# Modulation conditions as 128-column stationary tiles, and a bias table's store moved into layer 0's MLP

### Which function is being tuned?

```python
def first_block(...):
    for i in range(DEPTH):                                # DEPTH = 2
        sh1, sc1, gt1, sh2, sc2, gt2 = ada_mods(c, w_ada[i], b_ada[i])
        csh1, csc1, cgt1, csh2, csc2, cgt2 = ada_mods(c_ctx, w_ada[i], b_ada[i])
        h_lat = modulate(rms_norm(x, g_mix_pre[i]), sh1, sc1)
        h_ctx = modulate(rms_norm(ctx, g_mix_pre[i]), csh1, csc1)
        ...                                               # pool mixer (i = 0), attention (i = 1)
        x = x + gt1 * rms_norm(y_lat, g_mix_post[i])
        m_lat = sq_relu_mlp(modulate(rms_norm(x, g_mlp_pre[i]), sh2, sc2), w_mlp_in[i], w_mlp_out[i])
        x = x + gt2 * rms_norm(m_lat, g_mlp_post[i])
```

### What does the change do?

The condition tiles get 128 columns each, of which columns 4 to 127 are zeros, written by one VectorE copy; a matmul on them fills all 128 rows of a bank, and rows 0 to 3 are read as before. To make room, `cond` shares a tile of 1024 columns (`spare`) with four tiles that only the second block uses. The table's store stands behind the first bias row of layer 0's MLP in GpSimd's program.

```diff
--- before.py
+++ after.py
@@ -84,7 +84,7 @@
     "scalar_layer1": ("y0_first", "v1_rows", "head_square", "k1_normed", "q1_normed", "k1_cols", "q1_cols"),
     "scalar_sparse": ("shifted", "blk_hi", "gelu_in", "gelu_tanh", "hid_cols", "kc_cols", "gate_cols", "gate_tanh", "nsa_v", "nsa_k_swapped", "cmp_exp", "pc_cols"),
     "scalar_forgetting": ("forget_cols", "forget_steps"),
-    "vector_preparation": ("cond_steps", "cond_split", "sel_rows", "wp_lo", "diff_full0", "diff_full1", "bias_rows", "mod_cols", "pre_scale", "gate_gain", "cols_full", "diag_r", "diag", "diff_lo", "ple_lo", "ple_mixed"),
+    "vector_preparation": ("cond_steps", "cond_split", "cond_padded", "sel_rows", "wp_lo", "diff_full0", "diff_full1", "bias_rows", "mod_cols", "pre_scale", "gate_gain", "cols_full", "diag_r", "diag", "diff_lo", "ple_lo", "ple_mixed"),
     "vector_layer1": ("rope_scaled", "rotate_swap", "rotate_cos", "rotated", "k1_rotated", "k1_ctx", "q1_rotated", "score1_top", "recip1"),
     "vector_sparse": ("blk_full", "blk_lo", "wg_hi", "wg_split", "gelu", "half_r", "gate_half", "spread_hid", "v_block", "cmp_bias", "cmp_biased", "cmp_max",
                       "cmp_less_max", "cmp_steps", "cmp_normed", "nsa_natural", "nsa_q", "nsa_k", "nsa_gated"),
@@ -199,7 +199,6 @@
     square_out = sb("square_out", [P, D])[:, :]
     diag = sb("diag", [P, 4, P])
     mod_select = sb("mod_select", [5, 2])
-    cond = sb("cond", [P, KT, 4], F32R)
     sel_rows = sb("sel_rows", [5, 2, P])
     gqk = sb("gqk", [P, 2, P])
     r_row = sb("r_row", [P, SEQ])
@@ -209,10 +208,10 @@
     head_row = sb("head_row", [P, 8])
     valid = sb("valid", [P, TT])
     cmp_bias = sb("cmp_bias", [P, 512])
-    gate_turn = sb("gate_turn", [48, SEQ])
-    gelu_in = sb("gelu_in", [P // 2, 256])
-    gelu_out = sb("gelu_out", [P // 2, 256])
-    ctx_hid = sb("ctx_hid", [P, 256])
+    spare, spare_r = with_twin("spare", [P, 1024])
+    cond = spare_r[:, :].rearrange("p (k n) -> p k n", n=P)
+    gate_turn, gelu_in, gelu_out = spare[0:48, 0:256], spare[0:HALF, 256:512], spare[0:HALF, 512:768]
+    ctx_hid = spare[:, 768:1024]
     psum = ctx.enter_context(nc.psum_tensor("psum", [P, 8, 512], F32))
     bank = lambda i: psum[:, i, :]
     table_dram = nc.dram_tensor("bias_tiles", [16, P, SEQ], F32)
@@ -507,7 +506,7 @@
                 for k in range(4):
                     for p, part in enumerate(parts):
                         last = k == 3 and p == 1
-                        step = mm(bank(ch)[0:4, :], cond[:, k_half * 4 + k, :], part[:, k, :], k_half == 0 and k == 0 and p == 0, k_half == 1 and last)
+                        step = mm(bank(ch), cond[:, k_half * 4 + k, :], part[:, k, :], k_half == 0 and k == 0 and p == 0, k_half == 1 and last)
                 step.then_inc(*mark("chunk_used", n))
             freed[ch] = ("mods_row", layer, m, ch)
 
@@ -2053,6 +2052,7 @@
 
             w.wait_ge(*at("cond_zeros"))
             w.wait_ge(*at("cond_tanh"))
+            e.tensor_copy(cond[:, :, 4:P], view(cond_pad, 2, [[4, KT], [0, P - 4]])).then_inc(*mark("cond_padded"))
             e.scalar_tensor_tensor(cond_full, cond_tanh, 1.0, cond_in, add, mult).then_inc(*mark("cond_steps", 0))
             w.wait_ge(*at("cond_steps", 0))
             e.tensor_scalar(cond_full, cond_full, 0.5, None, mult).then_inc(*mark("cond_steps", 1))
@@ -2712,8 +2712,6 @@
         e.tensor_tensor(wp_full, wp_full, view(pool_scale, 0, [[256, 4], [0, 2], [1, 256]]), ALU.mult).then_inc(*mark("wp_scaled"))
         b_ada(0, 2, 0)
         b_ada(0, 4, 1)
-        w.wait_ge(*at("bias_rows"))
-        load("at_table", (), table_dram.ap(), view(by_dist, P - 1, [[-1, P], [1, SEQ]]))
         tail("pool", 0)
         tail("pool", 1)
         b_ada(0, 3, 0)
@@ -2728,6 +2726,9 @@
         for slot, layer, m, ch in HALVES:
             if ch == 0:
                 b_ada(layer, m, slot)
+            if (layer, m, ch) == (0, 5, 0):
+                w.wait_ge(*at("bias_rows"))
+                load("at_table", (), table_dram.ap(), view(by_dist, P - 1, [[-1, P], [1, SEQ]]))
 
 
         tail("mlp0", 0)
```

### What did one profiled run look like?

How to read it: one execution, slowest core, us unless ns; L and a number is a source line. 1 busy time by engine, 2 the same in 40 slices (tenths; PEclk the granted TensorE clock), 3 DMA queues, 4 the chain that set the end, 5 groups by cost and what they waited for, 6 DMA issues and landing times.

```text
span 2314.7 us, 28199 instructions
## 1 busy us (share of the span) xinstructions
PE 2204.8 (95%) x11528; PEld 1816.6 (78%) x11528; DVE 1394.2 (60%) x1972; ACT 1126.1 (49%) x1657; POOL 140.6 (6%) x252
## 2 busy tenths in 40 slices
PE   6789999999899999899999989999989999989998
PEld 4467777878668888788889878888878887978887
DVE  4765445355557465776656757665566665577654
ACT  6464434254555345464435555444555444446443
POOL 2100000002100000000020000003000000000000
PEclk9799999999999999899999999999999999989999
DMA  9755445353325555245556305554625554625553
GB/s 347 184 179 167 146 160 172 104 182 121 127 73 162 185 197 188 95 147 194 186 181 205 114 5 165 193 188 170 200 79 172 192 184 167 216 70 173 193 188 109
DMA packets 222234, 375.03 MB, mean 162 GB/s; under 512 B 6970, under 2 KB 144490, under 8 KB 221978
## 3 DMA queue, kind: packets, MB, share of 16 engines
q1 hardware_dynamic: 216218, 354.56, 46.7%
q0 software_dynamic: 5888, 18.67, 3.0%
HBM read 370.03 MB, written 3.15 MB: 161 GB/s over the span
## 4 chain that ended last, share of the span: by engine, by line
PE 61%; DVE 5%; ACT 3%; issue 1%; POOL 0%; DVEq 0%; POOLq 0%; ACTq 0%
PE psum L478 60%; DVE raw_split L1913 1%; DVE work L2297 1%; ACT work L1636 1%; PE psum L552 0%; ACT square_out L1636 0%; ACT hi L1273 0%; ACT hcols_split L1353 0%; ACT work L1826 0%; ACT square_out L1293 0%; PE psum L957 0%; DVE square_out L2297 0%; DVE work L2356 0%; DVE square_out L2446 0%; PE psum L1179 0%
## 5 line engine op out<-in xcount | busy, mean ns | idle before, releaser
L1913 DVE TENSOR_TENSOR raw_split<-raw,hi 128x2048 fp32r<-128x2048 f32 x336 | 765.0, 2290 | 364.6 <-ACT hi L1273 363.7
L478 PE MATMUL psum<-hcols_split,hi 128*128 128x512 f32 (+1 forms) x2848 | 804.2, 355 | 5.8 <-DVE hcols_split L1967 5.7
L1273 ACT ACTIVATE hi<-raw 128x2048 fp32r<-128x2048 f32 x336 | 638.4, 1914 | 350.6 <-PE psum L478 249.8
L478 PE MATMUL psum<-hcols_split,raw_split 128*128 128x256 f32 (+1 forms) x2064 | 608.4, 295 | 0.0
L478 PE MATMUL psum<-hi,work_split 128*128 128x512 f32 x1856 | 577.1, 390 | 1.0 <-ACT mods L1308 1.0
L478 PEld LDWEIGHTS psum<-hcols_split,hi 128*128 128x128 f32 x2848 | 503.9, 191 | 89.2 <-issue 6.8
L478 PEld LDWEIGHTS psum<-hi,work_split 128*128 128x128 f32 x1856 | 348.4, 188 | 74.3 <-ACT mods L1308 1.4
L478 PEld LDWEIGHTS psum<-hcols_split,raw_split 128*128 128x128 f32 x2064 | 393.4, 191 | 10.1
L478 PE MATMUL psum<-raw_split,work_split 128*128 128x512 f32 x928 | 361.2, 389 | 0.0
L478 PE MATMUL psum<-hi,hcols_split 128*128 128x512 f32 (+1 forms) x960 | 299.9, 390 | 17.3 <-DVE hcols_split L1986 5.5
L478 PEld LDWEIGHTS psum<-hi,hcols_split 128*128 128x128 f32 x960 | 181.1, 191 | 57.6 <-issue 18.2
(11 more groups left out here) (306 smaller groups left out, 1639.1 us busy)
## 6 DMA issues: line engine op xcount, KB each, us to landing
raw<-in_mlp_w SPq DMA_DIRECT2D x128, 1024.0 KB, 5.2
raw<-in_w_ada SPq DMA_DIRECT2D x48, 1024.0 KB, 6.3
raw<-in_w_mlp_in SPq DMA_DIRECT2D x32, 1024.0 KB, 5.5
raw<-in_w_mlp_out SPq DMA_DIRECT2D x32, 1024.0 KB, 4.9
raw<-in_da_w_in SPq DMA_DIRECT2D x24, 1024.0 KB, 5.3
raw<-in_ple_gate_w SPq DMA_DIRECT2D x16, 1024.0 KB, 4.9
raw<-in_fox_w_in SPq DMA_DIRECT2D x12, 1024.0 KB, 5.4
raw<-in_nsa_w_in SPq DMA_DIRECT2D x10, 1024.0 KB, 5.4
```

What stands on the lines that cost most here:

```text
L478: return e.matmul(out_, lhs, rhs, start=start, stop=stop, skip_group_check=True)
L1273: act(hi[c % HI_SLOTS][:, :], raw[c % RAW_SLOTS][:, :], ACT.Copy).then_inc(*mark("chunk_hi", c))
L1913: e.tensor_tensor(twin(r), r, h.bitcast(F32), subtract).then_inc(*mark("chunk_lo", c))
```

### What were the times without the change?

| | before |
|---|---|
| time, median of 3 runs (lowest to highest) | 2312.76 us (2309.37 to 2314.35) |
| profiled execution: its time / its span | 2316.49 / 2314.7 us |
| mean granted TensorE clock | 0.974 |
| TensorE, VectorE, ScalarE busy | 95%, 60%, 49% |
| matmuls on cond, 128 x 4 stationary, 512 columns: number, mean duration | 384, 420 and 417 ns (high and low part of the weights) |
| matmuls on work_split, 128 x 128 stationary, 512 columns | 390 and 389 ns |
| DMA, mean over the span | 162 GB/s |

### What was predicted before the run?

The prediction took TensorE, starved of weight chunks in the preparation's first 140 us and always busy in layer 0's MLP, as the bound. It summed 2312.8 - 10 - 3 + 1 to about 2300.8 us, range 2292 to 2309 us.

### What happened to the run time?

Run time stayed within half a per cent, down by 0.23%.

| | before | after |
|---|---|---|
| time, median of 20 runs each (lowest to highest) | 2314.76 us (2309.37 to 2320.82) | 2310.15 us (2304.19 to 2318.28) |
| ratio after / before, 95% interval | | 0.9977 [0.9969, 0.9984] |
| profiled execution: its time / its span | 2316.49 / 2314.7 us | 2314.34 / 2312.5 us |
| mean granted TensorE clock | 0.974 | 0.975 |

The change gains 0.23%, some 5 us, where 12 us were forecast. The profiled execution of after is one of its slower ones (2314.34 us against a median of 2310.15), so its span says less than the points at which the two traces begin to differ.

The account below looks back on a forecast made before the run.

Parts of the forecast that it names:

- The store's wait: Preparation: ScalarE's 11.4 us wait for a w_ada chunk behind the table's store goes, less a chunk's own time: 10 us gained.
- The store in the MLP: Layer 0's MLP: the moved store needs most DMA engines some 20 us, chunks held in advance cover nearly all: 1 us lost.
- The rival named in the forecast: Layer 0's MLP: the store starves it, an 18 us stall against 10 us won, about 2320 us; chance of slower 0.05.
- The clock: Preparation: one half modulation on the path, sixteen matmuls on cond, runs at full instead of half clock: 3 us gained.
- The second reason for the clock: Preparation: with the long wait gone, the clock's fall behind it goes too; part of the 3 us gain.
- The VectorE copy that fills the padding: Preparation, before the first chunk arrives: one copy of 992 columns, about 1 us, claimed to be free.

### Why was the prediction wrong?

The time moved the way that was forecast, but the gain was 5 us and not 12, and the measured 2310.15 us lies above the forecast range of 2292 to 2309 us.

- **The main cause of the outcome.** The change is two changes with opposite effects. Moving the bias table's store alone gives 2304.6 us against 2314.7 us, ratio 0.9954 [0.9941, 0.9966]. Padding the condition tiles alone gives 2320.5 us, ratio 1.0022 [1.0008, 1.0036]. Their product is 0.9976, and both together measured 0.9977 [0.9969, 0.9984]. The store's move is worth 10 us, and the padding takes 5 us of it back.
- **The store's wait, counted at 10 us: borne out in size.** The store of 2 MB stood among the weight chunks, and behind it ScalarE waited 11.4 us for a chunk. With the store moved away that wait is gone (TensorE is busy 7.56 us from 90 to 100 us, where it was 1.46), and the move alone measured 10.1 us, where the wait and the price in the MLP together were counted at 9 us. One reading in this step was wrong: from 90 to 100 us the DMA engines do not carry the store, as the forecast said. They move 373 GB/s there, where the store moves about 100 GB/s, and it had landed at 91.7 us; they carry the chunks that were held up behind it.
- **The store in the MLP, counted at 1 us back: right.** With the store's move alone, the way from the context tokens' turn at the MLP's start to its last half modulation takes 356.2 us where it took 355.5 us: 0.7 us. (A half modulation is sixteen matmuls that multiply the condition tiles with 512 columns of modulation weights.) The store still takes 24.9 us to land. The rival named in the forecast, a starved MLP at 2320 us, did not come about.
- **The clock, counted at 3 us of gain: this is the step that failed.** The forecast gave two reasons for it. The first was that tiles of 128 columns would keep the array busier and so the clock up. The padding did the reverse. In layer 0's MLP every trace with 128 columns in both places, four of four, shows three stretches of some 3.5 us at the half clock; the kernels with 4 columns in the MLP, three of three, have none in a half modulation (two of them have one of 1.7 us far behind, after a wait). Each stretch lies in a padded half modulation behind small matmuls, of 5 rows, on the modulation rows, and makes it 5.4 us long, where it takes 3.85 us without a stretch and 3.7 us with 4 columns. The way that is 355.5 to 356.2 us long with 4 columns in the MLP is 361.5 to 361.8 us long with 128 in both places. That is 5.6 us between the kernel with the store's move alone and the changed kernel: three times 1.5 us of stretches, and 1.1 us because padded half modulations are slower without a stretch as well (six behind small matmuls by 0.15 us each, eight others by 0.03 us). The sign of the term was wrong: 5 us of loss instead of 3 us of gain. These 8 us cover the 7.4 us by which the gain, 4.6 us, fell short of the 12 us. The other 2.0 us between 2300.8 and 2310.15 us are that the kernel before took 2314.76 us and not the 2312.8 us of the sum.
- **The second reason for the clock, that the fall behind the long wait would go with it,** fits the traces, but as a part of the store's move. The low-clock time up to 145 us (one minus the granted clock, summed) fell from 23.9 us to 15.4 and 13.7 us in the two kernels with the store moved and 4 columns in the preparation. The padding lowered it no further: 15.4 to 18.8 us in the four traces with the store moved and 128 columns there. How the 10.1 us of the move divide between the wait and the clock is not measured; part of the low clock falls into waits, where it costs nothing.
- **What the padding is not.** It is not its zeros: filled with copies of the conditions the kernel took 2310.9 us, with three stretches in the same half modulations. It is not the new place of the tiles: where the MLP's matmuls read 4 columns of the same tile, no half modulation has a stretch. It is hardly the rate at the full clock: the matmuls stay 0.23 us apart with 128 columns, while their weight loads run beside them (a median of 188 ns for 128 columns, 85 ns for 4). The Trainium skill, on the page "TensorE: Matmul & The Clock Gate", section "LDWEIGHTS (loading the stationary operand)", says that a weight load's time goes by the columns of the tile and not by its rows; the trace agrees in direction, 188 ns against 85 ns. Only the first start behind small matmuls is 0.34 us from the next instead of 0.23 us. The VectorE copy that fills the padding took 0.68 us, where about 1 us was counted.
- **What stays open.** Why a wide tile behind the small matmuls lets the clock fall where a narrow one does not is not shown; loading 128 columns and filling 128 rows of the result were not told apart, and no width between 4 and 128 was run. Nor does a wide tile behind small matmuls suffice: over five traces 13 of 30 such half modulations had a stretch. With 4 columns in the preparation alone, and so with the changed kernel's MLP as it is, the kernel took 2308.0 us (0.9963 [0.9951, 0.9976]) and its trace has one stretch instead of three. With 4 columns in the MLP alone it took 2306.6 us (0.9959 [0.9945, 0.9972]). These intervals overlap each other and that of the changed kernel. What fits is that the stretches depend also on when the MLP's work falls, which the preparation's length sets; that reading is argued, not shown. Whether the padding also costs something in the preparation is open: the MLP's turn began at 129.4 to 132.5 us in the traces with the store moved and 128 columns there, at 126.5 and 129.9 us with 4, so that single traces of one width differ by as much as the widths.

The same page of the Trainium skill, "TensorE: Matmul & The Clock Gate", section "What's actually happening", says that the monitor that sets the clock runs freely and does not start with the kernel, so that the same work can meet it at another point. The traces do not bear this out, nor do they rule it out: in three executions with the same widths and the same order of transfers the stretches came in the same three half modulations each time, and with the store in its old place (at 260, 295 and 405 us) one came in one of these and two in others.

### What carries over to other kernels?

A stage that is short of weights can gain about what its wait shows when a bulky transfer that nobody needs soon is moved to a stage with transfer slack: here 10.1 us in all, for a wait of 11.4 us and a price of 0.7 us in the MLP. Widening a stationary tile did not keep TensorE's clock up here, though its weight load was hidden and the matmuls stayed 0.23 us apart at the full clock. Look at the granted clock of every stretch that the tile touches, the well-fed ones too: 5.6 us were lost where TensorE never waited. Two changes in one should be timed apart, as one gain hid one loss of half its size.

### What did the runs show of the hardware?

- TensorE can be granted the lower of its two levels (1.2 GHz of 2.4 GHz) while it is never idle in the records. In the changed kernel the windows from 364 to 368 us read 2.00 us busy of 2.00 and a granted clock of 0.58 and 0.57; four rows of its profile:

```profile
362.00:364.00 2.00, 2.00 (x15) 1.80 (x15) 1.29 (x3) 1.46 (x2) 0.48 (x1) 1.00 0.80 218
364.00:366.00 2.00, 2.00 (x7) 1.57 (x6) 0.99 (x1) 0.98 (x1) 0.00 (x0) 0.58 0.80 308
366.00:368.00 2.00, 2.00 (x7) 1.58 (x6) 1.31 (x1) 1.71 (x1) 0.00 (x0) 0.57 0.50 113
368.00:370.00 2.00, 2.00 (x11) 1.61 (x10) 1.77 (x1) 0.79 (x2) 0.00 (x0) 1.00 1.07 365
```

- Ahead of this fall TensorE ran sixteen small matmuls (128 x 2 results from 5 rows) in 1.9 us and then wide tiles at the full rate for 1.3 us. In another trace, with the store in its old place, the clock was low already at the first wide tile behind them (263.41 us). With 4 columns in place of 128, none of 18 such places in three traces shows a fall.
- The spread of one kernel's time follows its clock. Over the 20 runs of the changed kernel, from 2304.19 us at a mean granted clock of 0.978 to 2318.28 us at 0.972, the correlation of time and clock is -0.81. The span of a single profile of it (2312.5 us) is therefore a poor measure of a difference of 5 us; twenty runs gave an interval of 3.5 us.
- The store's 2 MB, in overlapping rows of 1 KB, moved at about 100 GB/s with the DMA engines nearly full: from 80 to 85 us of the kernel before, share 0.97 at 97 GB/s (the row below). Weight chunks reach 373 GB/s at a share of 1.03 from 90 to 100 us of the same trace. By its bytes alone, at that rate, it would have taken about 5.6 us (an estimate) and not 24.9 us.

```profile
80.00:85.00 5.00, 5.00 (x24) 2.15 (x24) 5.00 (x7) 2.66 (x5) 1.55 (x3) 1.00 0.97 97
```
